# Values as the stationary operand in attention and retention, two heads side by side, outputs transposed back

### What does this kernel compute?

```python
s = jnp.einsum('bhgqd,bhkd->bhgqk', qi, k_all).astype(jnp.float32) * scale
p = jax.nn.softmax(s, axis=-1).astype(v_all.dtype)
return jnp.einsum('bhgqk,bhkd->bhgqd', p, v_all)
...
scores = jnp.einsum('bhnid,bhnjd->bhnij', qc, kc) * dmat[None, :, None]
inner = jnp.einsum('bhnij,bhnjd->bhnid', scores, vc)
```

### What does the change do?

In attention the values of a key tile (128 keys x 64) become the stationary operand and the transposed probabilities (128 keys x 128 queries) the moving one. The two units of a pair write the two halves of the partitions of one PSUM tile (64 stationary columns each). VectorE copies this tile to SBUF, TensorE transposes it, and VectorE divides from there. The same is done in retention, where the moving operand has 256 columns and ScalarE makes both copies. The buffers of the transposed probabilities go from two to four, those of the weighted scores from ten to twelve.

```diff
-                def output(i):
-                    u, n = us[i], before + i
-                    pe.wait_ge(pT_ev, n + 1)
-                    if n >= 2:
-                        pe.wait_ge(o_ev, n - 1)
-                    for c, kt in enumerate(u["keys"]):
-                        last = mm(ps[:, 4 + n % 2, 0:HD], R2[:, 1, (n % 2) * HALF + c * P:(n % 2) * HALF + (c + 1) * P],
-                                  z[:, kt, u["v"]:u["v"] + HD], start=(c == 0), stop=(c == len(u["keys"]) - 1))
+                def output(j):
+                    m = before // 2 + j
+                    pe.wait_ge(pT_ev, 2 * m + 2)
+                    if m:
+                        pe.wait_ge(oT_kept, m)
+                    keys = us[2 * j]["keys"]
+                    for c, kt in enumerate(keys):
+                        for side in range(2):
+                            v = us[2 * j + side]["v"]
+                            last = mm(ps[HD * side:HD * (side + 1), 4, 0:P], z[:, kt, v:v + HD],
+                                      probsT(2 * m + side)[:, c * P:(c + 1) * P], start=(c == 0), stop=(c == len(keys) - 1))
                     last.then_inc(o_mm, 1)
 
+                def output_transposed(j):
+                    m = before // 2 + j
+                    pe.wait_ge(oT_kept, m + 1)
+                    if m:
+                        pe.wait_ge(o_ev, 2 * m)
+                    tp(ps[:, 5, 0:P], outT(m), ident).then_inc(oT_mm, 1)
+
                 scores(0)
-                for j in range(len(us) // 2 + 1):
+                for j in range(len(us) // 2 + 2):
                     if 2 * j + 2 < len(us):
                         scores(j + 1)
+                    if j >= 2:
+                        output_transposed(j - 2)
                     if 2 * j < len(us):
                         probs_transposed(2 * j)
                         probs_transposed(2 * j + 1)
-                    if j:
-                        output(2 * j - 2)
-                        output(2 * j - 1)
+                    if 1 <= j <= len(us) // 2:
+                        output(j - 1)
...
+                def output(pair, which):
...
+                    for x, (j, kk, kt) in enumerate(parts):
+                        for side in range(2):
+                            v = R_V + HD * (2 * pair + side)
+                            last = mm(ps[HD * side:HD * (side + 1), 7, c0:c0 + 256], z[:, kt, v:v + HD],
+                                      ret_weights(ret_job(l, pair, j, side))[:, 1 - kk, :],
                                       start=(x == 0), stop=(x == len(parts) - 1))
...
+                def output_transposed(pair):
+                    pe.wait_ge(roT_kept, l * N_RH // 2 + pair + 1)
+                    for t in range(q_tiles(l)):
+                        last = tp(ps[:, 7, t * P:(t + 1) * P], ret_outT[:, t, :], ident)
+                    last.then_inc(roT_mm, 1)
...
                     if l == 0:
                         ada_total(ADA_RET[2 * pair])
-                        output(2 * pair, far)
-                    output(2 * pair + 1, near)
-                    if l == 0:
+                        output(pair, (2,))
                         ada_parts(ADA_RET[2 * pair + 1])
-                        output(2 * pair + 1, far)
                         ada_total(ADA_RET[2 * pair + 1])
+                output_transposed(N_RH // 2 - 1)
...
+                def kept(pair):
+                    nq = q_tiles(l)
+                    act.wait_ge(ro_mm, l * N_RH // 2 + pair + 1)
+                    A(ret_outT[:, 0:nq, :], ps[:, 7, 0:nq * P].rearrange("p (t d) -> p t d", d=P), ACT.Copy).then_inc(roT_kept, 1)
...
+                def output_kept(j):
+                    m = before // 2 + j
+                    dve.wait_ge(o_mm, m + 1)
+                    if m >= 2:
+                        dve.wait_ge(oT_mm, m - 1)
+                    V.tensor_copy(outT(m), ps[:, 4, 0:P]).then_inc(oT_kept, 1)
```

More of the change, by code:

```diff
@@ L187 @@
 RET_ADA_BANK = 5
-RET_BUFS = 10
+RET_BUFS = 12
 def ret_job(l, pair, j, side):
@@ L371, in trunk @@
         pT_mm, pT_ev, o_mm, o_ev = sem("pT_mm"), sem("pT_ev"), sem("o_mm"), sem("o_ev")
+        oT_kept, oT_mm, roT_kept, roT_mm = sem("oT_kept"), sem("oT_mm"), sem("roT_kept"), sem("roT_mm")
         behind_ready, decay_exp, w_ready = sem("behind_ready"), sem("decay_exp"), sem("w_ready")
@@ L405, in ada_bank, with probsT, outT @@
             return RET_ADA_BANK if job in ADA_RET else ROUTE_BANK.get(job, job % 2)
+        ret_outT = z[:, :, R_K:R_K + P]
+        def probsT(n):
+            return R2[:, 1, n % 2 * HALF:(n % 2 + 1) * HALF] if n % 4 < 2 else R1[:, 0, n % 2 * HALF:(n % 2 + 1) * HALF]
+        def outT(j):
+            return R1[:, 1, j % 2 * P:(j % 2 + 1) * P]
         def ret_weights(job):
@@ L411, in ret_weights @@
                 return R2[:, i // 2, i % 2 * HALF:(i % 2 + 1) * HALF].rearrange("p (k c) -> p k c", k=2)
-            c0 = (A_K, N_K, N_V)[i // 2 - 2]
+            c0 = (A_K, N_K, N_V, R_K + P)[i // 2 - 2]
             return z[:, i % 2 * 2:i % 2 * 2 + 2, c0:c0 + 256]
@@ L710, in scores @@
                                     last.then_inc(rscore_mm, 1)
[L712 to L723, removed]
+                def output(pair, which):
+                    done = l * N_RH // 2 + pair
+                    if done:
+                        pe.wait_ge(ro_ev, done)
+                    parts = [(j, kk, kt) for j in which for kk, kt in enumerate(jobs[j][0])]
+                    c0 = 0 if which[0] == 0 else 256
+                    for x, (j, kk, kt) in enumerate(parts):
[3 more added lines that the diff above has]
+                                      ret_weights(ret_job(l, pair, j, side))[:, 1 - kk, :],
                                       start=(x == 0), stop=(x == len(parts) - 1))
-                    if tiles[-1] == q_tiles(l) - 1:
+                    if which[-1] == nj - 1:
                         last.then_inc(ro_mm, 1)
+                def output_transposed(pair):
[3 more added lines that the diff above has]
+                    last.then_inc(roT_mm, 1)
                 scores(0)
-                near, far = range(0, LT), range(LT, NT)
                 for pair in range(N_RH // 2):
@@ L732, in retention @@
                         scores(pair + 1)
+                    if pair:
+                        output_transposed(pair - 1)
                     if l == 0:
@@ L735, in retention @@
                     pe.wait_ge(rscore_w, ret_job(l, pair, nj - 1, 1) + 1)
-                    output(2 * pair, near)
+                    output(pair, (0, 1))
                     if l == 0:
                         ada_total(ADA_RET[2 * pair])
-                        output(2 * pair, far)
-                    output(2 * pair + 1, near)
-                    if l == 0:
+                        output(pair, (2,))
                         ada_parts(ADA_RET[2 * pair + 1])
-                        output(2 * pair + 1, far)
                         ada_total(ADA_RET[2 * pair + 1])
+                output_transposed(N_RH // 2 - 1)
             def out_projection(l, t):
@@ L1075, in transposed_moved @@
                     act.wait_ge(pT_mm, n + 1)
-                    if n >= 2:
-                        act.wait_ge(o_mm, n - 1)
-                    A(R2[:, 1, (n % 2) * HALF:(n % 2) * HALF + cols], ps[:, 2 + n % 2, 0:cols],
+                    if n >= 4:
+                        act.wait_ge(o_mm, n // 2 - 1)
+                    A(probsT(n)[:, 0:cols], ps[:, 2 + n % 2, 0:cols],
                       ACT.Copy).then_inc(pT_ev, 1)
@@ L1103, in decays, with moved @@
                     A(T[:, 7, 0:LAGS], lag, ACT.Exp, bias=lg[:, 2, b:b + 1], scale=lg[:, 1, b:b + 1]).then_inc(decay_exp, 1)
[L1105 to L1110, removed]
+                def kept(pair):
+                    nq = q_tiles(l)
+                    act.wait_ge(ro_mm, l * N_RH // 2 + pair + 1)
+                    A(ret_outT[:, 0:nq, :], ps[:, 7, 0:nq * P].rearrange("p (t d) -> p t d", d=P), ACT.Copy).then_inc(roT_kept, 1)
+                def moved(pair):
+                    nq = q_tiles(l)
+                    act.wait_ge(roT_mm, l * N_RH // 2 + pair + 1)
+                    A(z[:, 0:nq, R_Q + P * pair:R_Q + P * (pair + 1)],
+                      ps[:, 7, 0:nq * P].rearrange("p (t d) -> p t d", d=P), ACT.Copy).then_inc(ro_ev, 1)
                 act.wait_ge(behind_ready, l + 1)
@@ L1122, in retention @@
                         last.then_inc(silu_g, 1)
+                    if pair:
+                        moved(pair - 1)
                     for r in (2 * pair, 2 * pair + 1):
@@ L1126, in retention @@
                             A(ada_partial(ADA_RET[r]), ps[:, RET_ADA_BANK, :], ACT.Copy).then_inc(ada_kept, 1)
-                    moved(2 * pair)
-                    moved(2 * pair + 1)
+                    kept(pair)
+                moved(N_RH // 2 - 1)
             def moe(l):
@@ L1273, in _ @@
                 merged = sum(q_tiles(m) for m in range(l))
```

(26 more changed lines are left out.)

### Where does the old version spend its time?

How to read it: one execution, slowest core, us unless ns; L and a number is a source line. 1 busy time by engine, 2 the same in 40 slices (tenths; PEclk the granted TensorE clock), 3 DMA queues, 4 the chain that set the end, 5 groups by cost and what they waited for, 6 DMA issues and landing times.

```text
span 1391.5 us, 13795 instructions
## 1 busy us (share of the span) xinstructions
PE 1104.6 (79%) x5360; PEld 661.9 (48%) x5360; DVE 501.9 (36%) x1015; ACT 364.2 (26%) x706; POOL 118.6 (9%) x190
## 2 busy tenths in 40 slices
PE   2499999978799599999887169999668588877870
PEld 0178786754346255555332068877535232323320
DVE  1443465544645333433000472465533600000002
ACT  2242226544112123323100262345611000010001
POOL 1100003001101200000000200021000010000001
PEclk9789999979897799999999669999968599999995
DMA  9871328018706899999999723345024299999963
GB/s 327 302 228 64 121 72 276 16 62 291 239 31 222 331 368 335 349 360 348 429 429 396 279 85 106 101 149 176 16 101 187 105 384 427 428 427 428 427 290 121
DMA packets 73607, 341.90 MB, mean 246 GB/s; under 512 B 6421, under 2 KB 8500, under 8 KB 61245
## 3 DMA queue, kind: packets, MB, share of 16 engines
q1 hardware_dynamic: 55712, 284.18, 52.7%
q0 software_dynamic: 16960, 53.88, 11.0%
q10 hardware_dynamic: 864, 2.87, 0.6%
HBM read 326.07 MB, written 24.67 MB: 252 GB/s over the span
## 4 chain that ended last, share of the span: by engine, by line
PE 54%; DMA 22%; DVE 12%; ACT 5%; issue 3%; SPq 2%; POOL 1%; POOLq 0%; DVEq 0%; ACTq 0%
DMA sb_ring<-in_w_exp 16%; PE ps L824 16%; PE ps L757 6%; PE ps L617 5%; PE ps L618 5%; PE ps L619 5%; DVE sb_r L1320 4%; PE ps L680 2%; SPq L477 2%; DVE sb_z L1320 2%; DMA sb_ring<-in_w_ada 1%; PE ps L655 1%; PE ps L670 1%; PE ps L766 1%; PE ps L588 1%
## 5 line engine op out<-in xcount | busy, mean ns | idle before, releaser
L824 PE MATMUL ps<-sb_ring,sb_z 128*64 128x512 f32 (+2 forms) x1216 | 299.6, 629 | 40.5 <-DMA sb_ring<-in_w_exp 36.7
L824 PEld LDWEIGHTS ps<-sb_ring,sb_z 128*64 128x64 f32 (+2 forms) x1216 | 113.0, 147 | 209.5 <-issue 208.9
L617 PE MATMUL ps<-sb_win_hi,sb_h_hi 128*128 128x512 f32 (+3 forms) x368 | 143.5, 390 | 33.4 <-DVE sb_win_lo L1320 31.4
L618 PE MATMUL ps<-sb_win_lo,sb_h_hi 128*128 128x512 f32 (+3 forms) x368 | 142.1, 386 | 0.0
L619 PE MATMUL ps<-sb_win_hi,sb_h_lo 128*128 128x512 f32 (+3 forms) x368 | 141.5, 385 | 0.0
L1320 DVE TENSOR_TENSOR sb_win_lo<-sb_ring,sb_win_hi 128x512 fp32r<-128x512 f32 (+1 forms) x112 | 73.1, 671 | 122.1 <-ACT sb_win_hi L1051 122.1
L865 PE MATMUL ps<-sb_ring,sb_r 128*64 128x512 f32 (+1 forms) x480 | 94.2, 652 | 24.9 <-DMA sb_ring<-in_w_exp 24.9
L1051 ACT ACTIVATE sb_win_hi<-sb_ring 128x512 fp32r<-128x512 f32 (+1 forms) x112 | 66.8, 613 | 145.7 <-PE ps L619 145.7
L617 PEld LDWEIGHTS ps<-sb_win_hi,sb_h_hi 128*128 128x128 f32 x368 | 73.5, 200 | 49.3 <-issue 31.2
L1800 DVE COPY sb_z<-ps 128x512 f32<-128x512 f32 x20 | 13.8, 692 | 224.2 <-PE ps L865 213.3
L564 PE MATMUL ps<-sb_ring,sb_c_col 128*32 128x512 f32 x384 | 60.5, 739 | 36.7 <-DMA sb_ring<-in_w_ada 32.1
(11 more groups left out here) (198 smaller groups left out, 1377.7 us busy)
## 6 DMA issues: line engine op xcount, KB each, us to landing
sb_ring<-in_w_exp SPq DMA_DIRECT2D x96, 2048.0 KB, 17.5
sb_ring<-in_w_ada SPq DMA_DIRECT2D x24, 2048.0 KB, 12.0
sb_ring<-in_w_in SPq DMA_DIRECT2D x10, 2048.0 KB, 18.0
y_scratch<-sb_z POOLq DMA_DIRECT2D x20, 512.0 KB, 11.1
sb_ring<-in_w_out SPq DMA_DIRECT2D x4, 2048.0 KB, 9.0
y_scratch<-in_zeros POOLq DMA_DIRECT2D x15, 512.0 KB, 15.2
sb_z<-mod_scratch POOLq DMA_DIRECT2D x10, 512.0 KB, 5.4
sb_ring<-in_w_in SPq DMA_DIRECT2D x2, 1536.0 KB, 6.7
```

The source lines that it names most:

```text
L617: mm(o, x_hi, w_hi[:, lo:hi], start=(k == 0), stop=False)
L618: mm(o, x_hi, w_lo[:, lo:hi], start=False, stop=False)
L824: last = mm(ps[at, m, :], xgT[n % 2][:, k, at], ring[:, blocks[half] % RING, k * F:(k + 1) * F], start=(k == 0), stop=(k == KD - 1))
```

### What were the times without the change?

| | before |
|---|---|
| median of 3 runs | 1396.74 us (1391.98 to 1397.46) |
| profiled execution | 1393.4 us, its span 1391.5 us |
| granted TensorE clock, mean | 0.896 of full |
| TensorE matmul busy | 1104.6 us (79%) |
| TensorE weight load busy | 661.9 us (48%) |
| VectorE busy | 501.9 us (36%) |
| ScalarE busy | 364.2 us (26%) |
| attention output matmuls, L680 | 48.0 us busy, 400 instructions |
| retention output matmuls, L721 | 39.7 us busy, 240 instructions |

### Did it help?

Run time went down by 0.6%.

The changed kernel takes 1387.41 us (median of 9 runs, 1384.44 to 1390.34) against 1396.74 us (median of 9 runs, 1391.98 to 1398.57): a ratio of 0.994, 95% interval 0.9923 to 0.9958, so it is faster by 0.6%, or 8.4 us by the ratio, 5.9 to 10.8 us by the interval. The profiled execution after took 1388.49 us, its span 1386.7 us (before 1393.4 and 1391.5). The granted TensorE clock is 0.892 (0.896), TensorE matmuls are busy 1080.9 us (1104.6), weight loads 621.4 us (661.9), VectorE 500.5 us (501.9), ScalarE 364.0 us (364.2).

A forecast was written before the change was run, and what follows sets the result against it. TensorE was taken to bound the attention of layer 0. Gains of 6 + 2 us for attention in layers 0 and 1 and 3 + 3 us for retention made 14 us, hence 1383 us, range 1371 to 1396.

The forecast's parts named there:

- two heads share the array: Attention outputs: 128 columns could take 0.06 us each, a pair with four key tiles about 1.0 us instead of 1.73.
- the 128-wide weight load set the old pace: Old attention outputs: 0.108 us an instruction is more than 64 moving columns should need, so the weight load seems to set it.
- Attention of layer 0 worth 6 us: Twenty pairs in layer 0: some 0.5 us saved per pair with four key tiles, half for shorter ones; 6 us taken.
- ScalarE was to become the limit: Attention of layer 0: ScalarE needs 0.69 + 0.20 + 0.60 us per unit with four key tiles, 3.0 us a pair.
- Attention of layer 1 worth 2 us: Layer 1: the first twelve units hide behind the 13.08 us bias load; only the eight after it gain, 2 us.
- Retention of layer 0 worth 3 us: Layer 0: output work halves and near outputs precede the modulation product; second copy and transposes cost some 1 us; net 3.
- Retention of layer 1 worth 3 us net of the way back: Layer 1: last pair's 7.10 us become some 3.5 plus 1.2 for the way back; earlier pairs give a little; 3 us.
- The gains reach the end: After attention and retention: everything later follows the attention, weights are prefetched as before, so all 14 us reach the end.
- The way to slower: Short 64-column tiles don't overlap, 0.11 us each; transposes and copies add some 8 us: 1405 us; chance of slower 0.10.

### Why was the prediction right in direction, and what in it was off?

The kernel became 0.6% faster, 1396.74 to 1387.41 us; 1383 was forecast, within 1371 to 1396. The main cause is the attention of layer 0: TensorE bounds it, and with the values as the stationary operand two heads run on the two halves of the array at once. Its output matmuls, 240 instructions there, are busy 17.5 us in place of 29.1 us, and the stretch from the first scores to the end of attention shrinks from 68.24 to 61.52 us. With the new attention alone and the old retention the kernel was 4.9 us faster (ratio 0.9965, 0.9943 to 0.9986), with the new retention alone 4.0 us (0.9971, 0.9952 to 0.999), with both 8.4 us (0.994, 0.9923 to 0.9958).

- That two heads share the array, so that a pair of units with four key tiles needs about 1.0 us for its outputs in place of 1.73 us: right, 1.02 us were measured. Two instructions start 7 ns apart, one on each half, and the next two 0.109 us later; one after another the old ones came at 0.112 us. With all matmuls of one head issued before those of the other, half of the overlap went in the pairs with four key tiles, the pair took 1.51 us, and the kernel kept 4.7 of its 8.4 us.
- That the 128-wide weight load set the old pace: borne out by durations, and not shown by a run that changes it alone. A 64-column weight load takes 0.053 us in the trace (16 in 0.85 us of busy time); the 128-column ones took 0.117 us (64 in 7.5 us), close to the old pace of the output instructions, 0.112 us from start to start. The Trainium skill, in TensorE: Matmul & The Clock Gate, section LDWEIGHTS (loading the stationary operand), gives a load time in proportion to the columns, columns over 1.2 in ns, so 53 and 107 ns by an estimate; this trace agrees for 64 columns and is 10% above it for 128. The Trainium skill, in TensorEngine Tiling (Array Packing), section Performance Considerations, names this very exchange of operands, with two column tiles, for a moving side of 64 columns, and in its section Theoretical Speedup a gain of up to 2x; here it was 1.7x on the outputs of the long pair and 1.4x on the short one.
- Attention of layer 0 worth 6 us: right, 6.7 us, and partly by luck. Four pairs of units, two long and two short, took 12.37 us before and 10.76 us after, so 1.6 us less; over twenty pairs that makes 8.0 us. The prediction cut its own sum because ScalarE was to become the limit, with 3.0 us of work for a long pair. It did not: ScalarE is busy 40.3 of the 61.5 us, and the three mean durations that the prediction added up (0.69, 0.20 and 0.60 us) overlap in time, so that a unit with four key tiles takes ScalarE about 1.25 us (one from 236.70 to 237.96 us in the changed kernel) and not 1.49. What kept the gain at 6.7 us was not forecast: about 0.9 us less is gained in the last four pairs, where TensorE waits for VectorE's copies of the outputs, and 0.4 us less around VectorE's addition of the mask (2.28 us), for which TensorE waits 0.33 us. With that addition moved four pairs earlier the stretch took 62.02 us in place of 61.52.
- Attention of layer 1 worth 2 us, because the bias load hides its first twelve units: the mechanism is right, and the size is blurred by the clock. It was 1.1 us (27.95 us at a mean granted clock of 1.00 to 26.81 us at 0.88, from the landing of the bias). At 0.94 in both, the old code took 28.99 us and the new code 26.63 us, 2.4 us less.
- Retention of layer 0 worth 3 us, as 4 us of gain less 1 us for the second copy and the transposes: the gain was right and the way back was mis-sized. Up to the landing of the last small row of biases in the chain the new retention was 4.2 us faster (57.32 to 53.13; 52.55 with the new retention alone). Behind it 2.6 us were given back (4.44 to 7.04 us; 7.17 with the new retention alone), so 1.6 us were left. The transposes back wait for the last block of the modulation product and its total, of which the total used to stand behind the last outputs; and the faster outputs left TensorE idle for 3.86 us in place of 0.33 before that block, whose 16 matmuls then took 3.34 us at a granted clock of 0.58 in place of 1.92 us at 1.00.
- Retention of layer 1 worth 3 us net of the way back: 2.7 us (37.50 to 34.76), 3.1 us with the new retention alone; a third trace of the same code had 0.9 us, with the last pair's outputs at 3.66 us in place of 1.96. The size came out for another reason in part. VectorE finished the last weights 29.9 us into the stretch before and after, and from there on the kernel before needed 7.6 us and the changed one 4.9 us. In these 4.9 us stand the way back of the pair of heads before (1.6 us), which was not forecast, the last pair's outputs (1.96 us at full clock, where 3.5 was forecast from the lower one) and its own way back (1.35 us).
- "The gains reach the end": this step failed for a part. Attention and retention of both layers together became 12.2 us shorter in the traces, close to the 14 forecast, and 8.4 us are measured; in those two traces the difference at the end is 4.8 us. 4.9 us went in two DMA waits that vary in every trace (14.5 to 19.6 us together in six traces). 1.7 us went in routing: from the last router matmuls to the gather of the tokens 32.0 us passed in all four traces with the new retention and 30.4 and 29.9 us in the two with the old. 1.0 us of it is a lower granted clock, 0.67 in place of 0.97, over sixteen matmuls there. Why it falls was not settled, and for the executions without a trace nothing parts the lost time.
- The way to slower, that the tiles don't overlap with short moving operands: it did not come, since they overlap. But its price was about right: an instruction on one half still costs 0.109 us, and without the overlap 16 of them would take 1.75 us by an estimate, as before the change. No run took the overlap away whole.

### What carries over to other kernels?

Where an output is only 64 columns wide, exchanging the operands lets two outputs run on the two halves of the array at once, and that is where the gain was: 0.112 us an instruction before, two in 0.109 us after. Issue the two halves in alternation, one matmul each. With one head after the other the long pairs kept only half of the overlap, and the attention of layer 0 took 66.02 us in place of 61.52. The transposes back cost little where other TensorE work stands between copy and transpose, and 2.6 us where they stood at the end behind a product that had nothing to do with them. Before letting a saving through to the end, ask what runs beside it and what comes behind it: retention of layer 0 shed 11 us of output matmuls (21.1 to 10.0 us busy) for under 2 us at its end. And a long piece of another engine in the chain of waits is not the time that was lost to it: 2.2 us of VectorE stood in the chain, and TensorE had waited 0.33 us.

### What did the runs show of the hardware?

Two instructions of 128 moving columns on different 64-column halves start 7 ns apart and the next two 0.109 us later, so 16 take 1.02 us. A full-width f32 instruction of 512 columns takes 0.43 us (13.73 us for 32), so 128 columns alone would take 0.107 us by an estimate in proportion: each half takes its columns at the full pace. In retention, with 256 columns, two on one half start 0.216 us apart, at the lower clock 0.427 us.

The halves also overlap when the heads are issued one after the other, but only over a short distance: the second series of starts begins together with the fifth of the first eight, or at once where the first has only four. This held in all 20 and 10 pairs of attention, and in the retention too. Whether that distance is four instructions or something else that comes to the same here was not tried.

The clock in a short burst went with how long TensorE had stood idle before it, at the last block of the modulation product in layer 0. After 0.33, 0.40 and 1.97 us of idling its 16 matmuls took 1.92, 1.92 and 1.97 us at a granted clock of 1.00; after 3.28, 3.46 and 3.86 us they took 3.46, 3.69 and 3.34 us at 0.56, 0.50 and 0.58, mostly the lower level (1.2 GHz). That is six traces at one place, without a run that changes the idling alone.

The clock that TensorE gets in a short burst differed between kernels with the same code there. Windows on the token matmuls of the routing, before, after, and with the new attention alone:

```profile
458.00:463.00 5.00, 1.96 (x16) 1.86 (x16) 3.52 (x13) 0.00 (x0) 0.48 (x1) 0.97 0.99 423
```

```profile
450.00:455.00 5.00, 3.01 (x16) 2.89 (x16) 2.61 (x8) 0.00 (x0) 0.00 (x0) 0.67 0.99 426
```

```profile
448.50:453.00 4.50, 1.96 (x16) 1.86 (x16) 3.09 (x10) 0.00 (x0) 0.00 (x0) 0.98 1.03 441
```

Sixteen instructions take 3.01 us at a granted clock of 0.67 and 1.96 us near full clock (2.4 GHz), after nearly the same work ahead of them: 1.0 us in the chain without any change in the code there. In the three more kernels with the new retention, one of them with the old attention, the same sixteen took 2.90, 2.97 and 3.03 us.
